# More expert blocks computed ahead of the gates in a two-layer PEER stage

### Which function is being tuned?

```python
def _peer(xn, w_q, subkeys, u_tab, v_tab):
    ...
    q = (t @ w_q).reshape(n_tok, PEER_HEADS, 2, SUB_DIM)
    sc = jnp.einsum("thpd,hpnd->thpn", q, subkeys).astype(jnp.float32)
    sv, si = lax.top_k(sc, PEER_TOPK)
    ...
    g = jax.nn.softmax(top_v, axis=-1)
    ...
        u = jnp.take(u_tab, ic, axis=0)
        h = jnp.einsum("cd,ced->ce", xc, u)
        a = gc.astype(xc.dtype) * jax.nn.gelu(h, approximate=False)
        return jnp.einsum("ce,ced->cd", a, jnp.take(v_tab, ic, axis=0))
```

### What was edited?

34 u blocks of each expert layer are computed early, not 30: 21 ahead of the gates, 11 among them (mostly one after every fifth batch, not every sixth), and two behind the last batch. Four more gelus need a place, so all of x is put aside and fetched back, not half of it.

```diff
-LEAD = 30
-LEAD_FIRST = 20
-LEAD_AFTER = (3, 9, 15, 21, 27, 33, 39, 45, 51, 63)
+LEAD = 34
+LEAD_FIRST = 21
+LEAD_AFTER = (2, 7, 12, 17, 23, 28, 33, 38, 44, 49, 55, 63, 63)
 KEPT = LEAD - 2
-IN_X = D // T
+IN_X = TT * D // T
...
-        aside = nc.dram_tensor("x_aside", [P, D], F32, kind="Internal").ap()
+        aside = nc.dram_tensor("x_aside", [P, TT, D], F32, kind="Internal").ap()
...
             if j < KEPT:
-                return X[:, 0, (j - KEPT + IN_X) * T:(j - KEPT + IN_X + 1) * T]
+                return X[:, (j - KEPT + IN_X) // 4, (j - KEPT + IN_X) % 4 * T:((j - KEPT + IN_X) % 4 + 1) * T]
             return gl[:, j % 2, :]
...
                 for b in range(64):
                     batch(b, first=b < 4)
-                    if b in LEAD_AFTER:
-                        lead(LEAD_FIRST + LEAD_AFTER.index(b))
+                    for n, at_b in enumerate(LEAD_AFTER):
+                        if at_b == b:
+                            lead(LEAD_FIRST + n)
...
-                        sp.dma_start(aside, X[:, 0, :]).then_inc(S("x_aside"), 16)
+                        sp.dma_start(aside, X[:, :, :]).then_inc(S("x_aside"), 16)
...
-                sp.dma_start(X[:, 0, :], aside).then_inc(S("x_back"), 16)
+                sp.dma_start(X[:, :, :], aside).then_inc(S("x_back"), 16)
```

### What did one profiled run look like?

The page is one execution under the profiler, slowest core; times in us unless marked ns, Lnnn a source line. Parts: engine busy times, 40 slices in busy tenths (PEclk is TensorE's granted clock), DMA queues, the critical chain, the costliest instruction groups (busy, mean ns, idle before and its releaser), DMA issues.

```text
span 2733.9 us, 44351 instructions
## 1 busy us (share of the span) xinstructions
PE 2563.1 (94%) x14322; PEld 2225.2 (81%) x14322; DVE 2004.5 (73%) x3586; ACT 1298.7 (48%) x1920; POOL 765.3 (28%) x770
## 2 busy tenths in 40 slices
PE   7879997899899998999999999789998999999998
PEld 6679875798789887888888888669887888888887
DVE  6768756687557998577777777567997577777776
ACT  4656546565444155444444444564165444444443
POOL 0300003000000201255555555130101255555554
PEclk9999999899999999999999999999999999999999
DMA  6146641366554412666666666424413666666664
GB/s 196 47 128 181 191 133 43 116 184 190 157 169 155 140 62 93 195 186 187 185 190 187 189 185 184 131 71 146 146 55 108 192 185 190 187 189 185 189 189 144
DMA packets 169934, 422.53 MB, mean 155 GB/s; under 512 B 13373, under 2 KB 65981, under 8 KB 169582
## 3 DMA queue, kind: packets, MB, share of 16 engines
q1 hardware_dynamic: 162080, 414.40, 49.6%
q10 hardware_dynamic: 7758, 6.85, 0.8%
HBM read 419.06 MB, written 2.13 MB: 154 GB/s over the span
## 4 chain that ended last, share of the span: by engine, by line
PE 83%; DVE 9%; ACT 3%; issue 3%; DVEq 1%; POOL 1%; DMA 0%; ACTq 0%; POOLq 0%; SPq 0%
PE PS L449 18%; PE PS L451 18%; PE PS L450 18%; PE PS L676 13%; PE PS L677 7%; PE PS L757 6%; DVE oh L1934 3%; DVE oh L1931 1%; PE PS L785 1%; DVE lo L1367 1%; PE PS L604 1%; DVEq L1934 1%; PE PS L732 1%; ACT arena L982 1%; DVE arena L1504 0%
## 5 line engine op out<-in xcount | busy, mean ns | idle before, releaser
L1367 DVE TENSOR_TENSOR lo<-raw,hi 128x1024 fp32r<-128x1024 f32 x724 | 1080.1, 1516 | 533.6 <-ACT hi L913 531.6
L913 ACT ACTIVATE hi<-raw 128x1024 fp32r<-128x1024 f32 x724 | 756.1, 1053 | 345.0 <-PE PS L451 330.9
L676 PE MATMUL PS<-xx,hi 128*128 128x512 f32 x1568 | 559.7, 397 | 0.0
L677 PE MATMUL PS<-xx,lo 128*128 128x256 f32 x1568 | 440.2, 281 | 0.0
L449 PE MATMUL PS<-hi,Ah 128*128 128x512 f32 x1024 | 404.5, 395 | 12.3 <-DVE lo L1367 7.1
L451 PE MATMUL PS<-hi,Al 128*128 128x512 f32 x1024 | 405.2, 396 | 0.0
L450 PE MATMUL PS<-lo,Ah 128*128 128x512 f32 x1024 | 404.7, 395 | 0.0
L676 PEld LDWEIGHTS PS<-xx,hi 128*128 128x128 f32 x1568 | 294.8, 188 | 71.1
L449 PE MATMUL PS<-xx,hi 128*128 128x256 f32 x1152 | 329.9, 286 | 2.5 <-DVE xx L1415 2.5
L450 PE MATMUL PS<-xx,hi 128*128 128x256 f32 x1152 | 328.8, 285 | 0.0
L451 PE MATMUL PS<-xx,lo 128*128 128x256 f32 x1152 | 328.7, 285 | 0.0
(11 more groups left out here) (222 smaller groups left out, 3554.6 us busy)
## 6 DMA issues: line engine op xcount, KB each, us to landing
raw<-in_peer_u SPq DMA_DIRECT2D x256, 512.0 KB, 3.6
raw<-in_peer_v SPq DMA_DIRECT2D x256, 512.0 KB, 4.4
raw<-in_ffn_w_up SPq DMA_DIRECT2D x88, 512.0 KB, 3.6
raw<-in_ffn_w_down SPq DMA_DIRECT2D x44, 512.0 KB, 4.0
raw<-in_peer_w_q SPq DMA_DIRECT2D x32, 512.0 KB, 3.9
raw<-in_da_w_qkv SPq DMA_DIRECT2D x24, 512.0 KB, 3.9
raw<-in_conv_w_in SPq DMA_DIRECT2D x24, 512.0 KB, 3.6
raw<-in_attn_w_qkv SPq DMA_DIRECT2D x12, 512.0 KB, 4.5
```

The costliest lines, as they stand in the source:

```text
L676: pe.matmul(both, hi[:, s, w], xx[:, :, k, :], start=k == 0, stop=False)
L677: m = pe.matmul(both[:, 0, :], lo[:, s, w], xh[:, k, :], start=False, stop=k == KD - 1)
L913: cp.activation(hi[:, s, 0:size], raw[:, s, 0:size], ACT.Copy).then_inc(hi_made, 1)
L1367: V.tensor_tensor(lo[:, s, 0:size], raw[:, s, 0:size], hi[:, s, 0:size].bitcast(F32), ALU.subtract).then_inc(lo_made, 1)
```

### What were the times without the change?

| | |
|---|---|
| time, median of 3 runs | 2737.14 us (2735.11 to 2740.12) |
| profiled execution | 2735.65 us, span 2733.9 us |
| TensorE matmul busy | 2563.1 us (94%) |
| VectorE busy | 2004.5 us (73%) |
| ScalarE busy | 1298.7 us (48%) |
| GpSimd busy | 765.3 us (28%) |
| chain that ended last | PE 83%, DVE 9%, ACT 3%, issue 3% |
| early u blocks, layer 0 | 889.7 us to 1069.4 us; nine of them among the gates, from 962 us, one behind the last batch |

### What was expected?

The prediction took TensorE to set the pace in each layer's expert stage. Saving 22.3 us there, less 13.7 us for the blocks at the gate stage's two ends, nets 8.6 us: 2728.5 us, range 2724 to 2733.

### Did it help?

New time over old: 0.9973, so close to no change.

| | before | after |
|---|---|---|
| median | 2736.5 us (10 runs, 2729.7 to 2741.2) | 2730.1 us (10 runs, 2723.5 to 2733.3) |
| ratio | | 0.9973, 95% interval 0.9962 to 0.9984 |
| span of the profiled run | 2733.9 us | 2728.6 us |

The change is faster, by 6.4 us between the medians and by 7.4 us by the ratio (0.0027 x 2736.5; the interval is 4.4 to 10.4 us).

What follows compares the result with a forecast made beforehand.

Steps and rivals of the forecast that it cites:

- What a u block is worth: Expert stage, TensorE: each u block taken out saves about 2.79 us; four per layer in two layers give 22.3 us.
- Among the gates extra blocks are free: Gate stage: a block every five batches needs 8.31 us on TensorE, 8.15 on VectorE; buffers absorb 0.16, so no cost.
- The strongest rival: Gate stage: the gates can't take in two extra blocks; 27.5 us cost against 22.3 us, 2742.3 us; no chance given separately.
- The 21st block ahead of the gates: Ahead of the gates: 20 blocks end just as the selection does, so one more costs some 3.4 us per layer.
- The second block behind the last batch: Behind the last batch: last gelu precedes first split in ScalarE's program order, so everything moves by 3.46 us per layer.
- All of x put aside: Transfers of x: 1 MB each way instead of 512 KB, with 0.62 of the queues used; cost put at nothing.

### Why was the prediction right?

It gave 2728.5 us, a gain of 8.6 us on the 2737.1 us first measured for the kernel before. Measured were 2730.1 us, a gain of 6.4 us between the medians and of 7.4 us by the ratio 0.9973 (interval 4.4 to 10.4 us). The main cause of the gain is that four u blocks per layer leave the stage where u and v take turns and TensorE is never idle, which shortens the layer by 11.2 us. It is small because only two of the four are hidden, those among the gates; the one ahead of the gates and the one behind the last batch give back 3.46 us each. In the traces that is 4.3 us less in layer 0 and 4.6 us less in layer 1, 8.9 us in all, close to the 8.6 us of the forecast; the times of whole runs bound the gain only to 4.4 to 10.4 us.

- **What a u block is worth.** It was put at 2.79 us, from 5.56 us for a u,v pair and 2.77 us for a v block alone. In the traces four pairs fewer shorten the stretch of pairs by 22.4 us, four v blocks more lengthen the stretch before it by 11.2 us: 2.8 us each. TensorE is busy there for 100 of 100 us, so its work is the time.
- **Among the gates extra blocks are free.** It was said that VectorE sets the pace there, 1.63 us a batch against 0.97 us on TensorE, and that a block of 3.46 us after every fifth batch fits in. The gate stage took 103.49 us with nine blocks inside and 103.52 us with eleven. VectorE was busy for 102.4 of them before and 102.5 after, TensorE for 94.5 and 99.5. In the changed kernel with one of its two blocks behind the last batch moved in as a twelfth, the stage took 103.4 us in layer 1, and 104.5 us in layer 0, where one block ran partly at the clock's lower level. The strongest rival, 2742.3 us because the gates could take in no more, is refuted by this.
- **The 21st block ahead of the gates costs its whole length.** It was said that the 20 blocks end just as VectorE has the selection ready. With one block moved from the gates to this place, and nothing else changed, the first gate came 76.1 us after the first early block, not 72.6 us, and both layers were 3.4 us longer (2743.8 us against 2737.0 us, ratio 1.0018, interval 1.0007 to 1.0030).
- **The second block behind the last batch costs its whole length, though TensorE waits 3.54 us right behind it.** It was said that the wait is ScalarE's program order: all gelus first, the split of the first v block behind them. In the trace ScalarE runs the gelu, two copies of weighted gates and the split one after the other, though that v block's transfer had been issued 43 us before the split; a kernel with another order was not run. With one block moved from the gates to this place alone, the wait was 3.54 us as before, and came 3.46 us later (2745.0 us against 2737.0 us, ratio 1.0029, interval 1.0017 to 1.0041). From the other side, the changed kernel with this block moved in among the gates took 2718.5 us, ratio 0.9944 (interval 0.9924 to 0.9965) to the kernel before.
- **All of x put aside is free.** It was put at nothing, by the load of the queues after the gates, where x is fetched back; x is put aside earlier, ahead of the early blocks. With both larger transfers alone in the kernel before, the ratio was 1.0002 (interval 0.9990 to 1.0015), and the two expert layers together were as long as before.

The two profiled spans differ by 5.3 us only (2733.9 and 2728.6 us), though the expert layers are 8.9 us shorter; the other 3.6 us lie outside the stages that were changed. Of these 2.8 us come ahead of them: the first early block starts at 892.5 us after, at 889.7 us before. In the window from 100 to 200 us, in code that the change leaves alone, TensorE's granted clock is 0.90 after and 0.95 before. The other 0.8 us lie between the two expert layers.

The Trainium skill, "Perfetto Trace Analysis", section "Optimization Strategy", says that a kernel whose busiest engine changes over time may gain from interleaving such stretches. The traces agree for the blocks laid among the gates, where VectorE is the busiest (102.4 of 103.5 us), and show the limit of it at the two ends of that stage, 3.46 us a block.

### What carries over to other kernels?

Work that is moved to fill the idle time of an engine is free only as far as that idle time is waiting for an engine which the moved work doesn't hold up. Sum both engines' work over the stage (here 12 x 3.46 + 64 x 0.97 = 103.6 us against 64 x 1.63 = 104.3 us), and fill it to there before anything goes to its ends. By the same sum a thirteenth block would make it 107.1 us and not fit; this is an estimate, and it was not run. An idle gap right behind a place is no slack when the engine waited for must first handle the result of the moved work: here the gap of 3.54 us only moved. Four extra blocks a layer brought 7.4 us with two at the ends, and 15.3 us (0.0056 x 2737.0; interval 9.6 to 20.8 us) with three among the gates and one ahead.

### What did the runs show of the hardware that was not expected?

With an early block after the very first gate batch, that block took 5.30 us in layer 0, not 3.62 us. TensorE had waited 2.74 us for the first batch, and the window of PE from 955 to 975 us (busy, granted clock, DMA share, GB/s) has a clock of 0.91 here and of 1.00 in the changed kernel:

```profile
955.00:975.00 20.00, 17.26 (x100) 0.91 0.26 77
```

```profile
955.00:975.00 20.00, 16.26 (x89) 1.00 0.34 106
```

The clock's lower level, 1.2 GHz and not 2.4, held for part of that block. In layer 1 of the same run no early block is so long (none of its matmuls takes over 382 ns, the longest in layer 0 takes 635 ns), so the dip isn't a fixed price of the place. Nor does the wait alone bring it: TensorE waits the same 2.74 us there in layer 1 and in the changed kernel, and the blocks behind it take 3.62 us. Behind the wait of 3.54 us ahead of the first v matmul, matmuls at the lower level (0.63 us, not 0.40) stand in both layers of all six profiles. The Trainium skill, "TensorE: Matmul & The Clock Gate", section "What's actually happening", says that the clock is gated by how busy TensorE has been of late; the traces agree so far as the slow matmuls stand behind idle stretches, and don't tell why one wait of 2.74 us is followed by a dip and the others are not.

The start of the first expert layer, behind some 885 us of code that no kernel here changes, wanders from 884.6 to 892.5 us over the six profiles, about as much as the whole change is worth. It goes with the clock: the two that start at 892.5 us have 0.90 from 100 to 200 us and 0.86 from 400 to 500 us, the two that start at 884.6 and 884.8 us have 0.94 and 0.95, then 0.91 and 0.93. From one profile of each kernel the gain would have read 5.3 us; the length of the changed layers gave 8.9 us.
